# Weights of an encoder layer stored in sixteen lanes, one for each DMA engine, instead of load by load

**Profile.** One profiled execution on the slowest core, in us unless ns is written; L12 is line 12 of the kernel. 1 busy time (PEld: TensorE's weight loads), 2 busy tenths in 40 slices (PEclk: granted clock), 3 DMA queues, 4 the chain that ended last, 5 costly groups with the idle time before them and its releaser, 6 DMA issues.

```text
span 807.0 us, 5503 instructions; the slowest of 8 cores (801.5 to 807.0 us)
## 1 busy us (share of the span) xinstructions
PE 595.2 (74%) x2366; PEld 201.3 (25%) x2366; DVE 115.3 (14%) x180; ACT 91.5 (11%) x175; POOL 26.0 (3%) x27
## 2 busy tenths in 40 slices
PE   0998999996775769678666777677667686666775
PEld 0433444431121212222111222222112122211223
DVE  3045100300002211310100101101010000000314
ACT  3001101121021101210100001100010000000312
POOL 5321000000000000000000000000000000000000
PEclk9999999999999877898999988999899999998988
DMA  8999999999999999999999999999999999999991
GB/s 259 308 335 337 341 336 338 341 336 339 338 334 341 340 344 338 342 335 344 339 343 343 346 333 339 342 342 341 338 343 340 342 342 344 339 344 339 340 328 55
DMA packets 19888, 266.05 MB, mean 330 GB/s; under 512 B 2380, under 2 KB 2892, under 8 KB 3480
## 3 DMA queue, kind: packets, MB, share of 16 engines
q1 hardware_dynamic: 19784, 265.44, 97.2%
q10 hardware_dynamic: 80, 0.26, 0.1%
HBM read 265.17 MB, written 0.52 MB: 329 GB/s over the span
## 4 chain that ended last, share of the span: by engine, by line
DMA 71%; PE 20%; issue 7%; ACT 0%; DVE 0%; SPq 0%; DVEq 0%; POOLq 0%; POOL 0%
DMA raw<-weight_pairs 71%; PE bank L904 12%; PE bank L899 7%; PE bank L937 0%; PE bank L982 0%; DVE out_t L858 0%; DVEq L181 0%; ACT shift L471 0%; ACT ka_t L506 0%; SPq L385 0%; PE bank L927 0%; DVE ffn L615 0%; POOLq L181 0%; POOL n_rstd L453 0%; SPq L404 0%
## 5 line engine op out<-in xcount | busy, mean ns | idle before, releaser
L904 PE MATMUL bank<-raw,h_s 128*64 128x512 f32 (+1 forms) x928 | 216.7, 618 | 89.4 <-DMA raw<-weight_pairs 89.4
L904 PEld LDWEIGHTS bank<-raw,h_s 128*64 128x64 f32 x928 | 66.5, 151 | 231.3 <-DMA raw<-weight_pairs 123.8
L904 PE MATMUL bank<-raw,hid_s 128*64 128x512 f32 x352 | 90.6, 664 | 39.0 <-DMA raw<-weight_pairs 39.0
L904 PE MATMUL bank<-raw,own_s 128*64 128x512 f32 x384 | 91.2, 626 | 20.6 <-DMA raw<-weight_pairs 20.6
L471 ACT COPY shift<-bank 64x512 f32<-64x512 f32 (+1 forms) x61 | 34.1, 560 | 541.8 <-PE bank L904 541.1
L899 PE MATMUL bank<-raw,win_s 128*128 128x512 f32 x160 | 76.3, 619 | 22.4 <-DMA raw<-weight_pairs 22.4
L904 PEld LDWEIGHTS bank<-raw,hid_s 128*64 128x64 f32 x352 | 25.8, 151 | 102.8 <-DMA raw<-weight_pairs 55.9
L904 PEld LDWEIGHTS bank<-raw,own_s 128*64 128x64 f32 x384 | 27.2, 142 | 82.0 <-issue 51.8
L899 PEld LDWEIGHTS bank<-raw,win_s 128*128 128x128 f32 x160 | 30.8, 197 | 60.5 <-issue 55.7
L904 PE MATMUL bank<-raw,att_s 128*64 128x512 f32 x128 | 32.3, 644 | 13.5 <-DMA raw<-weight_pairs 13.5
L904 PE MATMUL bank<-raw,mix_s 128*64 128x512 f32 x128 | 34.2, 690 | 8.1 <-DMA raw<-weight_pairs 7.5
(11 more groups left out here) (144 smaller groups left out, 235.6 us busy)
## 6 DMA issues: line engine op xcount, KB each, us to landing
raw<-weight_pairs SPq DMA_DIRECT2D x123, 2048.0 KB, 32.8
raw<-weight_singles SPq DMA_DIRECT2D x3, 1024.0 KB, 32.3
raw<-x_win SPq DMA_DIRECT2D x1, 1024.0 KB, 7.8
raw<-x_rest SPq DMA_DIRECT2D x1, 1024.0 KB, 10.4
raw<-weight_singles SPq DMA_DIRECT2D x2, 512.0 KB, 31.1
rope_kt<-rope_k SPq DMA_DIRECT2D x1, 256.0 KB
bias<-rpb_rows SPq DMA_DIRECT2D x1, 256.0 KB
y<-out_t SPq DMA_DIRECT2D x1, 256.0 KB, 2.9
```

The source lines that it names most:

```text
L904: ins = nc.tensor.matmul(bank[half, acc_bank(a), 0:width], stationary[NAMES[u]][:, k], moving, start=k < 2, stop=ends)
```

**Starting point.**

- time, median of 3 runs: 807.69 us (807.59 to 811.47)
- the profiled execution, its time: 808.78 us
- the profiled execution, span of its slowest core: 807.0 us
- spans of the eight cores: 801.5 to 807.0 us
- PE (TensorE matmul) busy: 595.2 us, 74% of the span
- DVE / ACT / POOL busy: 115.3 / 91.5 / 26.0 us
- bytes moved by the core's DMA engines: 266.05 MB, mean 330 GB/s
- chain that ended last: 71% DMA of paired weights, 20% PE

**Task.**

```python
def encoder_layer(h, p_l, ...):
    xn = rmsnorm(h, g_pre_mix)
    proj = xn @ w_in                       # 2048 -> 8704 columns
    qa, ka, va, qb, kb, vb, gate_a, gate_b = jnp.split(proj, offs, axis=-1)
    ...
    ya = neighbourhood_attention(qa, ka, va, rpb) @ w_branch_a
    yb = gqa_attention(qb, kb, vb) @ w_branch_b
    mix = (jax.nn.sigmoid(gate_a) * ya + jax.nn.sigmoid(gate_b) * yb) @ w_out
    h = h + rmsnorm(mix, g_post_mix)
    g, u = jnp.split(rmsnorm(h, g_pre_ffn) @ w_ffn_in, 2, axis=-1)
    h = h + rmsnorm((jax.nn.silu(g) * u) @ w_ffn_out, g_post_ffn)
    e = p_l @ w_ple
    return h + rmsnorm(jax.nn.sigmoid(h @ w_ple_gate) * e, g_ple)
```

**Patch.** The array of paired weights gets another order in memory, and the load another source address pattern. Before, the 128 rows of a load stood one after another (2.1 MB), and load followed load. Now the array has a leading dimension of sixteen lanes; a lane holds eight of the 128 rows of every load, load after load, and is 123 x 8 x 16,640 bytes = 16.4 MB long. A load takes its eight rows from each lane. The rows, their padding, the slots, the semaphores and the order of the loads are the same.

```diff
+LANES = 16
...
             def load_pair(c):
                 slot = slot_of("w", c)
                 slot_free(LOADS.index(("w", c + 1)))
-                sp.dma_start(raw[:, slot:slot + 2].rearrange("p s n -> p (s n)"), weight_pairs[c // 2][:, 0:2 * SUBS * N]).then_inc(
+                sp.dma_start(raw[:, slot:slot + 2].rearrange("p s n -> p (s n)"), weight_pairs[:, c // 2, :, 0:2 * SUBS * N]).then_inc(
                     raw_landed[slot // 2], 16)
...
-        "weight_pairs": np.pad(weights[:PAIRED].reshape(-1, 2, P, SUBS * N).transpose(0, 2, 1, 3).reshape(-1, P, 2 * SUBS * N),
-                               ((0, 0), (0, 0), (0, PAD))),
+        "weight_pairs": np.pad(weights[:PAIRED].reshape(-1, 2, LANES, P // LANES, SUBS * N).transpose(2, 0, 3, 1, 4).reshape(LANES, -1, P // LANES, 2 * SUBS * N),
+                               ((0, 0), (0, 0), (0, 0), (0, PAD))),
```

**Outcome.** Slower: a run takes 48.9% more time than it did.

| | before | after |
|---|---|---|
| time, median | 808.3 us (807.59 to 811.47) | 1206.12 us (1195.11 to 1211.61) |
| ratio | | 1.489, 95% interval 1.478 to 1.501 |
| spans of the eight cores | 801.5 to 807.0 us | 1105.7 to 1204.2 us |

The kernel became slower by half. The first lines are of the page of the kernel after, on its slowest core (core 6): the rate in 40 slices of 30 us, the packets, and the weights' queue. They answer to the earlier trace rows.

The account below looks back on a forecast made before the run. The prediction took the memory rate of the weight loads, about 340 GB/s, to bound the kernel, pacing about 770 us. With that rate unchanged, it added only 1 us to the kernel before (808.3 us): 809 us, range 795 to 830.

Parts of the forecast that it names:

- the kernel waits for the rate of the paired loads, and that 1% of rate is worth 7.7 us: Paired-weight loads: about 770 us are paced by the DMA rate of about 340 GB/s, 7.7 us per 1%.
- the change removes no byte, load, packet or wait: Paired-weight loads: no byte, load or wait is removed, so the sum is the rate alone.
- A load still has 128 runs of 16 KB, eight to an engine; only the addresses differ: Each paired load: same runs per engine, each engine reading through one lane, engines 16 MB apart instead of 133 KB.
- a longer issue would be hidden behind five loads in flight: Weights' queue: a load needs 32.8 us from issue to landing, about five loads, hiding any longer issue.
- two cores at almost the same rate show a common ceiling: Slowest core and core 5, different clocks, 340 and 339 GB/s: looks like a common ceiling, indifferent to where lanes lie.
- The 1 us added for runs that no longer share open regions of memory: Reads of paired weights: 1 us added for runs no longer sharing open memory regions, giving 809 us.
- The faster case: Paired loads: lanes keep engines out of each other's memory, 346 GB/s throughout, 13 us less, 794 us; faster 0.25.
- The slower case: Paired loads: far lanes collide more, rate falls to 333 GB/s, 16 us added, 824 us; slower 0.33.

**Why the prediction was wrong.**

**The main cause.** The kernel took 1206.12 us instead of 808.3. The loss comes from how a load is described, not from where the weights lie. With an outer dimension of sixteen in the source, loads run at about 222 GB/s instead of 340, because almost every 16 KB packet (one row of a load) takes about twice the 611 ns that it takes undisturbed (median 1184 ns). With weights load by load again, as in the kernel before, but described as sixteen groups of eight rows, the kernel took 1203.15 us; with the sixteen lanes in place, but described by one dimension of 128 rows, it took 806.08 us, 0.997 times the kernel before (0.993 to 1.000). These two kernels separate the cause from the distance. A third dimension in the description is not needed for the loss either: plain rows of 64 partitions at a time, from the old layout, took 1229.96 us.

**How the description slows the engines.** This part is inferred. A factor of two would come of sixteen engines that meet two by two at one entry into SBUF: 16 x 16,384 B / (2 x 611 ns) = 215 GB/s, an estimate from the undisturbed packet, beside 222 measured. That it is the written side that counts is supported by the kernel whose loads were cut into partitions 0 to 63 and 64 to 127, from the old layout: it took 1229.96 us, at 217 GB/s on its slowest core and 1178 ns for the median packet. A cause on the reading side would have to be the same for six layouts with the slow form (1188.6 to 1209.2 us) and absent from the two with the fast one.

The packet records add a sign of groups of four rows. Records that follow each other within a few nanoseconds can be joined to chains, each taken as one engine's work between two semaphore writes. On core 6 of the kernel after, from 100 to 1100 us, 826 of the 833 chains that can be followed have eight 16 KB packets, with medians by place of 1145, 1198, 1199, 1198, 1152, 1198, 1199 and 1196 ns: the fifth packet repeats the first. With loads of 64 partitions (core 3, the same window) 465 of 475 chains have four packets, at 1148, 1224, 1244 and 1211 ns. In the kernel before (core 3, 100 to 740 us, 434 chains of eight) the medians lie between 611 and 698 ns without such a pattern.

The Trainium skill, in SBUF — State Buffer, section "Door 1: The DMA port swizzle", says that DMA enters SBUF by sixteen ports, that partitions 0 to 3 and 32 to 35 share one, 4 to 7 and 36 to 39 another, and that 64 partitions reach only eight ports, at 27.2 GB/s each. The slowest core agrees: 8 x 27.2 = 218 GB/s, an estimate from that figure of the Trainium skill, beside its 217 GB/s with loads of 64 partitions. Core 4 of the same execution, at 271 GB/s from 100 to 900 us, was above it, which would fit engines that work on both halves at once and was not tested. The Trainium skill, in DMA: Bandwidth & Descriptors, section "The descriptor swizzle", says that in a load of 128 partitions each engine gets the eight partitions of one port, which is in keeping with the 49.5% of packets of up to 640 ns before. With sixteen groups in the source, the likely split is that engine e gets partitions 8e to 8e+7; by the table of ports in the Trainium skill these lie on two ports, and engines e and e+4 (e from 0 to 3 and from 8 to 11) share both, in the same order. No record names the engine or the partition of a packet, so this split is inferred; that the description decides, that the distance doesn't and that the loss is a factor of about two per packet is shown.

**The steps, one by one.**

- That the kernel waits for the rate of the paired loads, and that 1% of rate is worth 7.7 us: right. The 403 us between 258 MB at 340 and at 222 GB/s are the loss of 398 us to within 2%.
- That the change removes no byte, load, packet or wait: right (19888 packets, 266.05 MB before and after).
- "A load still has 128 runs of 16 KB, eight to an engine; only the addresses differ": this is the step that failed. The runs are the same, and eight to an engine is borne out by the chains above, but the description of the load differs too, and it alone costs the whole loss: 1203.15 us with the addresses nearly as in the kernel before, a median packet of 1162 ns where the kernel before had 645. Most likely it changes which eight runs an engine gets, and so which partitions it writes. The prediction took the same split over the engines for granted and looked at the source addresses alone.
- That a longer issue would be hidden behind five loads in flight: still so. The queue waited 937.1 us for free slots, and a load took 50.9 us to land, 5.4 times the 9.4 us that 2.1 MB need at 222 GB/s.
- That two cores at almost the same rate show a common ceiling to which the place of the weights is indifferent: the conclusion held for the place alone (806.08 us for rows 2 MB apart). As an argument against any loss of rate it was too short, since the loads of the new form met another ceiling, a third lower (222 against 340 GB/s).
- The 1 us added for runs that no longer share open regions of memory: no run shows such a cost. With rows 2 MB apart in the old form the kernel took 0.997 times as long as before (0.993 to 1.000).
- The faster case, lanes that keep the engines out of each other's memory and hold 346 GB/s for 794 us: not seen. The same rows far apart in the old form moved 340 GB/s and took 806.08 us.
- The slower case, far lanes that collide in memory and cost 16 us: the kernel did become slower, but by another mechanism and twenty-five times as much. Groups of eight rows 0.15, 0.4, 5.5 and 16 MB apart took 1203.15, 1188.6, 1193.07 and 1194 to 1212 us, differences of about the size found among executions of the kernel after alone (1195 to 1212).

**What to carry to other kernels.**

A reshaped source is a change of the transfer, not only of its addresses: keep the 128 partitions as the one outermost dimension of a load, and put lanes, blocks or padding into the row stride, as here with rows 2,046,720 bytes apart at no measurable cost (no other stride of that size was run). Loads over half the partitions can cost as much as an outer dimension of sixteen, here 1229.96 us against 809.13. When a transfer-bound kernel changes its rate by a large factor, look at the distribution of single packets first: a median at twice the undisturbed packet points to something that two engines share, and a part of the same run with the old form (here the last chunks, 314 ns for 8 KB beside 309 in the kernel before) points to the form.

**What the hardware showed that was not expected.**

Rows far apart in memory cost nothing measurable here: with the 128 rows of a load 2 MB from each other, on all eight cores, the steady rate stayed at 340 GB/s and the time at 0.997 of the kernel before (0.993 to 1.000).

The slow rate isn't permanent. In the kernel after, core 1 went faster for a while and then fell back; these are its windows from 500 to 1000 us (columns as in the windows above):

```profile
core 1: us, PE busy (x) PEld busy (x) DVE busy (x) ACT busy (x) POOL busy (x), PEclk, DMA share, GB/s
...
500.00:700.00 200.00, 126.85 (x408) 35.48 (x406) 12.65 (x18) 14.46 (x24) 0.00 (x0) 0.78 1.01 250
700.00:900.00 200.00, 147.50 (x488) 40.56 (x484) 11.91 (x17) 12.97 (x24) 0.00 (x0) 0.75 1.00 315
900.00:1000.00 100.00, 62.31 (x166) 16.47 (x168) 3.02 (x6) 2.61 (x6) 0.00 (x0) 0.65 1.01 218
```

315 GB/s and then 218 in the same form of load fit engines that slip out of step, so that those who share an entry are at different rows, and into step again; that is a reading, and no run here tested it. It would also explain the spread of the cores, 1105.7 to 1204.2 us.

TensorE was busy less and its granted clock was lower: on core 6 it was busy 490.63 of 640 us at a mean clock of 0.88 in the steady stretch before, and 632.54 of 1000 us at 0.77 after, a mean over times at 2.4 GHz (1.0) and at 1.2 GHz (0.5). The mean 128x512 matmul of the largest group on that core went from 697 to 868 ns. The lower clock isn't the cause of the loss: the DMA engines were busy throughout, and TensorE waited 394.2 us for them.
